# An overflow loop three experts ahead of the end, and the last expert's w2 in four blocks of columns

## Chip, cores and metric

One core of a Trainium2 chip runs the whole kernel. The metric is the time of one execution on the device in microseconds, lower is better.

## What is computed

A transformer block for 256 tokens of width 2048 in float32: modulation from `c`, an attention and retention mixer, then a mixture of experts, and a last RMS norm. What matters here is the end of it:

```python
def hier_moe(h, w_group, b_group, w_router, b_router, w1, w3, w2):
    ...                                   # each token: one group of 4, two of its 8 experts
def block_ffn(args):
    rows, e = args
    xb = hf[rows]
    return (jax.nn.silu(xb @ w1[e]) * (xb @ w3[e])) @ w2[e]
...
x = x + gate_f[:, None, :] * hier_moe(h2, ...)
return rmsnorm(x, norm_final_w)           # x * rsqrt(mean(x*x) + eps) * w
```

There are 32 experts; w1 and w3 are 2048x512 each and w2 is 512x2048, in all 12.6 MB for one expert. 512 pairs of token and expert are spread over them.

## The kernel before

The five engines run programs of their own, written out by hand and tied together by semaphores. Behind the mixer the kernel works through "items". An item is up to 32 token slots (`CAP`) of one expert. The first 32 items are the 32 experts; an expert with more than 32 tokens gets further items, the overflow items, whose number is known only on the chip (`n_over`, at most `OVER` = 15).

Weights pass through a ring of six slots of 2 MB in SBUF. SP issues the loads in order (`expert`, L476): four chunks of w1 and w3 (`w13`, L467), then two halves of w2 (`w2_half`, L472), each as soon as the semaphore `chunk_used` says that the slot's old chunk has been read.

One item on TensorE (`item`, L900) is:

- `hidden(n, (0,))`, the first half of the products with w1 and w3 (L844);
- `add_up(n - 1)`, which scatters the item before to its tokens (L895). `comb` is a matrix of weights, 32 rows of slots for each quarter of columns q, `yg` the gated expert output, quarter q of the 2048 columns on partitions 32q to 32q+31. So its eight products (two blocks b of 128 tokens, four q) use four different row groups of the array;
- `hidden(n, (1,))`, the second half, and `gather(n + 1)` (L857), the tokens of the next item;
- `turn_hidden(n)` (L869), a transposition, and `outputs(n)` (L881), the products with w2. Their q loop is the innermost: the four q write four different groups of 32 columns of the array, into one PSUM bank.

VectorE (`item`, L1548) gates the output with `gate_f` (L1516), adds scattered sums to `xs` in SBUF (L1535), multiplies the hidden values (L1452) and makes `xe` (L1440 to L1444) and `comb` (`weights_of`, L1518). ScalarE (`expert_act`, L1094) applies silu and copies the transposed values.

The order of the items is: 0 and 1 written out, 2 to 30 in a hardware loop (`Fori(2, E - 1)`), then a loop of 15 turns over the overflow items, each behind a test `t < items`, then expert 31 written out. SP, TensorE, ScalarE and VectorE each run such a loop of their own. Two tables, `start_tab` and `key_tab`, tell each item's first slot and key; `tables()` on VectorE (L1473) fills in the places behind 30, with one more entry for the last expert.

After the last item the end of the kernel is serial: `outputs`, `gate_answers`, `add_up` into eight banks, four `add_pair` on VectorE, squares of `xs` on ScalarE (L1118), a root for each b (L1122), and `final_norm(b)` (L1569), whose L1580 multiplies by the inverse root and the norm weights. SP stores the answer in four pieces of 512 KB (L516). `keep_warm` (L580) issues filler products.

Of the kernel before, what the change touches and what calls it, by code (L numbers as in the profile page):

```python
# [12 lines left out]
P = 128  # L13
# [19 lines left out]
EPS = 1e-6  # L33
ROUTE = 960
# [37 lines left out]
def build(nc, x, c, w_ada, b_ada, norm_mix_w, w_in, ret_norm_w, w_out, norm_ffn_w, w_group, b_group,  # L72
          w_router, b_router, w1, w3, w2, norm_final_w, decay, rows_dram, out):
    ctx = ExitStack()
    with ctx:
# [154 lines left out]
        square = buf_g[:, 0:8 * 512].rearrange("p (j n) -> p j n", n=512)  # L230

# [13 lines left out]
        last_add_ps = banks[4:8] + banks[0:4]  # L245
# [95 lines left out]
        out_ready = sem("out_ready")  # L341
# [42 lines left out]
        def _(sp):  # L384
# [117 lines left out]
            with sp.Fori(3, E - 1) as e:  # L502
# [10 lines left out]
            for h in range(4):  # L513
                b, q = h // 2, h % 2
                sp.wait_ge(out_ready, h + 1)
# [58 lines left out]
        def _(pe):  # L574
# [310 lines left out]
            def add_up(n, last_item=False):  # L885
# [4 lines left out]
                for b in range(NB):  # L890
                    if b == 1 and not last_item:
                        pe.wait_ge(added, n * 4 + 2)
                    for q in range(QS):
                        rows = slice(CAP * q, CAP * (q + 1))
                        last = mm((last_add_ps[QS * b + q] if last_item else add_ps[q])[:, :],  # L895
                                  comb[rows, b * P:(b + 1) * P], yg[rows, :], start=True, stop=True)
# [3 lines left out]
            def item(n, warm=(0, 0, 0), last_item=False):  # L900
# [20 lines left out]
            with pe.Fori(2, E - 1) as n:  # L921
# [3 lines left out]
            with pe.Fori(0, OVER) as t:  # L925
                with pe.If(t < items):
                    item(t + (E - 1))
# [6 lines left out]
        def _(act):  # L934
# [168 lines left out]
            with act.Fori(1, E - 1) as n:  # L1103
# [3 lines left out]
            with act.Fori(0, OVER) as t:  # L1107
                with act.If(t < items):
                    expert_act(t + (E - 1))
                act.end_ifs()  # L1110
            expert_act(items + (E - 1))

            for j in range(4):
                act.wait_ge(added, items * 4 + (4 * (E - 1) + j + 1))
                b, q = j // 2, j % 2
                for half in range(2):
                    col = q * 1024 + half * 512
# [507 lines left out]
```

## Time and profile before

| | us |
|---|---|
| three timed runs | 1555.18, 1555.38, 1551.51; median 1555.18 |
| profiled execution | 1553.77 |
| its span | 1552.0 |
| TensorE busy | 1127.3 (73%) |
| VectorE busy | 733.2 (47%) |
| ScalarE busy | 256.4 (17%) |
| DMA, mean over the span | 380 GB/s |

The profile is of one execution. Engines: PE is TensorE's products, PEld its weight loads, DVE is VectorE, ACT is ScalarE, SP issues most DMAs; a "q" behind an engine's name is its sequencer or queue. L844 is line 844 of the kernel. A float32 product leaves two records. In the page's slices each column is a fortieth of the span, 38.8 us.

### The profile page before, as it was taken

How to read it: one execution, taken by the hardware profiler on the slowest of the kernel's cores; microseconds unless marked ns; L12 is line 12 of the kernel's file. 1: busy time of each engine (PE TensorE's matmuls, PEld its weight loads, DVE VectorE, ACT ScalarE, POOL GpSimd, SP SyncE). 2: the span in 40 equal slices, each digit the busy share in tenths (PEclk: the TensorE clock that was granted, in tenths of full speed). 3: DMA queues.
4: the chain of work that ended last, by engine and by line, in shares of the span. 5: the costliest groups of instructions: out<-in, count | busy, mean ns of one | idle time of the engine just before them, and what ended most of it. 6: DMA issues, size and time to landing. Idle time of an engine off the chain costs nothing.

```text
span 1552.0 us, 24210 instructions
## 1 busy us (share of the span) xinstructions
PE 1127.3 (73%) x10106; PEld 727.1 (47%) x10106; DVE 733.2 (47%) x1117; ACT 256.4 (17%) x419; POOL 14.4 (1%) x35
## 2 busy tenths in 40 slices
PE   5669999999999998665666666566566566467545
PEld 2248999999997875232222222222222222223212
DVE  1047787788887945633233233233233234234224
ACT  2034444344434431000000000000000000000001
POOL 2000000000000000000000000000000000000000
PEclk9879999999999998788888788788788878888877
DMA  9999888899999973999999999999999999999993
GB/s 379 422 355 324 303 311 291 295 343 323 345 353 385 349 298 143 394 429 428 429 427 429 429 429 428 429 428 428 429 429 429 428 428 429 429 429 428 429 427 146
DMA packets 112890, 589.14 MB, mean 380 GB/s; under 512 B 8372, under 2 KB 66228, under 8 KB 75208
## 3 DMA queue, kind: packets, MB, share of 16 engines
q1 hardware_dynamic: 112056, 586.03, 93.5%
q10 hardware_dynamic: 784, 2.39, 0.4%
q8 instruction: 38, 0.62, 0.2%
q14 instruction: 12, 0.10, 0.0%
HBM read 586.28 MB, written 2.11 MB: 379 GB/s over the span
## 4 chain that ended last, share of the span: by engine, by line
DMA 49%; PE 41%; DVE 5%; ACT 2%; issue 2%; SPq 1%; DVEq 0%; ACTq 0%
DMA ring<-in_w 43%; PE bank L844 12%; PE bank L651 10%; PE bank L661 8%; DMA ring<-in_w_ada 5%; PE bank L673 4%; DMA ring<-in_w_out 1%; ACT w_hi L961 1%; DVE w_lo L1161 1%; PE bank L580 1%; SPq L469 1%; DVE ring L1200 1%; PE bank L589 1%; PE bank L895 0%; PE bank L881 0%
## 5 line engine op out<-in xcount | busy, mean ns | idle before, releaser
L844 PE MATMUL bank<-ring,c_route 128*32 128x256 f32 x4032 | 316.6, 483 | 238.0 <-DMA ring<-in_w 218.6
L1535 DVE TENSOR_TENSOR xs<-xs,bank 128x512 f32<-128x512 f32 x256 | 158.8, 682 | 452.6 <-PE bank L895 452.6
L844 PEld LDWEIGHTS bank<-ring,c_route 128*32 128x32 f32 x4032 | 163.8, 138 | 413.8 <-issue 369.7
L1161 DVE TENSOR_TENSOR w_lo<-ring,w_hi 128x1024 fp32r<-128x1024 f32 x144 | 176.0, 1225 | 85.5 <-ACT w_hi L961 85.2
L961 ACT CAST w_hi<-ring 128x1024 fp32r<-128x1024 f32 x144 | 150.9, 1050 | 253.1 <-PE bank L651 122.1
L1096 ACT ACTIVATE buf_a<-bank 64x256 f32<-64x256 f32 x32 | 12.1, 378 | 856.7 <-PE bank L844 856.7
L1200 DVE SCALAR_TENSOR_TENSOR ring<-ring,c_act 128x1024 f32<-128x1024 f32 x120 | 153.5, 1279 | 0.0
L651 PE MATMUL bank<-h_hi,w_hi 128*128 128x256 f32 x512 | 148.6, 290 | 5.2 <-DVE w_lo L1161 5.0
L651 PE MATMUL bank<-h_lo,w_hi 128*128 128x256 f32 x512 | 147.1, 287 | 0.0
L651 PE MATMUL bank<-h_hi,w_lo 128*128 128x256 f32 x512 | 147.1, 287 | 0.0
L895 PE MATMUL bank<-buf_a 32*128 32x512 f32 x512 | 74.8, 655 | 90.6 <-DVE xs L1535 79.7
L881 PE MATMUL bank<-ring,buf_a 128*32 128x512 f32 x1024 | 119.8, 596 | 18.2 <-issue 12.1
L661 PE MATMUL bank<-w_hi,h_hi 128*128 128x256 f32 x384 | 110.5, 288 | 0.0
L661 PE MATMUL bank<-w_lo,h_hi 128*128 128x256 f32 x384 | 108.7, 283 | 0.0
L661 PE MATMUL bank<-w_hi,h_lo 128*128 128x256 f32 x384 | 108.6, 283 | 0.0
L651 PEld LDWEIGHTS bank<-h_hi,w_hi 128*128 128x128 f32 x512 | 100.7, 197 | 6.3 <-DVE w_lo L1161 5.4
L651 PEld LDWEIGHTS bank<-h_lo,w_hi 128*128 128x128 f32 x512 | 100.8, 197 | 0.0
L651 PEld LDWEIGHTS bank<-h_hi,w_lo 128*128 128x128 f32 x512 | 100.6, 196 | 0.0
L895 PEld LDWEIGHTS bank<-buf_a 32*128 32x128 f32 x512 | 20.5, 186 | 130.4 <-DVE xs L1535 106.1
L661 PEld LDWEIGHTS bank<-w_hi,h_hi 128*128 128x128 f32 x384 | 73.7, 192 | 1.0 <-issue 0.8
L661 PEld LDWEIGHTS bank<-w_hi,h_lo 128*128 128x128 f32 x384 | 73.7, 192 | 0.2
L661 PEld LDWEIGHTS bank<-w_lo,h_hi 128*128 128x128 f32 x384 | 73.6, 192 | 0.0
(247 smaller groups left out, 985.7 us busy)
## 6 DMA issues: line engine op xcount, KB each, us to landing
ring<-in_w SPq DMA_DIRECT2D x190, 2048.0 KB, 23.0
ring<-in_w_ada SPq DMA_DIRECT2D x48, 2048.0 KB, 8.7
ring<-in_w_in SPq DMA_DIRECT2D x112, 512.0 KB, 6.8
ring<-in_w_out SPq DMA_DIRECT2D x8, 2048.0 KB, 10.3
buf_g<-in_w SPq DMA_DIRECT2D x2, 2048.0 KB, 17.2
buf_a<-in_x SPq DMA_DIRECT2D x1, 2048.0 KB, 16.7
xs<-in_x SPq DMA_DIRECT2D x1, 2048.0 KB, 12.8
out<-buf_b SPq DMA_DIRECT2D x4, 512.0 KB, 2.7
```

The lines of the kernel that those rows point to most:

```text
L469: sp.dma_start(slot_512(j), w13_v[m][:, e, 8 * hf:8 * hf + 8, :].rearrange("p o k n -> p (o k) n")).then_inc(moe_in[j], 16)
L580: mm(bank[:, 0:P], ones[:], ident[:], start=True, stop=True)
L651: last = mm(pair[h][:, 0:T], W[pw][:, qr, col:col + P], H[ph][:, 4 * qr + k, :], start=(qr, k, pw, ph) == (0, 0, 0, 0), stop=(qr, k, pw) = ...
L661: last = mm(pair[b][:, 0:CW], H[ph][:, 4 * qr + k, b * P:(b + 1) * P], W[pw][:, qr, k * CW:(k + 1) * CW], start=(qr, k, pw, ph) == (0, 0, ...
L673: last = mm(pair[b][:, :], mix[ph][:, 8 * hf + 2 * qr + k, b * P:(b + 1) * P], W[pw][:, qr, k * 512:(k + 1) * 512], start=(hf, qr, k, pw, ...
L844: last = mm(h_ps[g:g + CAP, 0:DE // 2], xe[:, 8 * hf + k, :], w[m][:, k, f * (DE // 2):(f + 1) * (DE // 2)], start=hf == 0 and k == 0, sto ...
L881: last = mm(y_ps[CAP * q:CAP * (q + 1), :], ggT[:, 2 * k + hf, :], w[:, k, q * 512:(q + 1) * 512], start=hf == 0 and k == 0, stop=hf == 1 ...
L895: last = mm((last_add_ps[QS * b + q] if last_item else add_ps[q])[:, :], comb[rows, b * P:(b + 1) * P], yg[rows, :], start=True, stop=True)
L961: nc.scalar.copy(w_hi[:, qr, :], quarter(place_of_w(u), qr)).then_inc(w_hi_ready, 1)
L1161: v.tensor_tensor(w_lo[:, qr, :], quarter(place_of_w(u), qr), w_hi[:, qr, :], ALU.subtract).then_inc(w_lo_ready, 1)
L1200: v.scalar_tensor_tensor(out=sum_, in0=slot_2048(n)[:, kk, cols], scalar=c_act[:, k:k + 1], in1=sum_, op0=ALU.mult, op1=ALU.add).then_inc( ...
L1535: last = v.tensor_tensor(piece, piece, ps[(2 * j + half) % len(ps)][:, :], ALU.add)
```

## The change

- The loops over single experts end at item 28 (`BASE` = 29). The overflow loop comes behind item 28; experts 29, 30 and 31 are written out behind it, on all four engines.
- `tables()` has other steps: overflow entries begin at `BASE`, and the last three experts' entries are copied to a place that depends on a register read from `n_over`.
- The last expert's w2 is loaded as eight DMAs of 512 KB, two for each block q of 512 columns, each block with its own semaphore.
- TensorE's last item ends in `tail`: it puts `xs` into PSUM by a product with the identity (`tail_start`), and then, block by block, makes the w2 products of block q, waits for its gate, and adds the scatter products to what is in PSUM.
- VectorE, block by block, gates and then multiplies the sums in PSUM by the norm weights into `xs`. ScalarE takes the squares from PSUM, block by block. One reduction, one root and one reciprocal follow for both b. Then three quarters of the answer are multiplied by the inverse root on VectorE and one on ScalarE, which also issues that quarter's store.

```diff
+LAST = 3
+BASE = E - LAST
...
+        tail_w2 = [ring[:, 4 + q // 2, (q % 2) * D:(q % 2 + 1) * D].rearrange("p (f k n) -> p f k n", f=2, k=2)
+                   for q in range(QS)]
...
-        last_add_ps = banks[4:8] + banks[0:4]
+        tail_y_ps = banks[2:4]
+        tail_ps = [banks[4:6], banks[6:8], banks[0:2], banks[4:6]]
...
-            def expert(n, e, parts=range(4)):
+            def expert(n, e, parts=range(4), last_item=False):
...
-                    w2_half(hf, e)
+                    if last_item:
+                        for q in (2 * hf, 2 * hf + 1):
+                            for f in range(2):
+                                sp.dma_start(tail_w2[q][:, f, :, :], w2_v[:, e, f, :, q * 512:(q + 1) * 512].rearrange(
+                                    "p o k n -> p (o k) n")).then_inc(tail_in[q], 16)
+                    else:
+                        w2_half(hf, e)
...
-            with sp.Fori(3, E - 1) as e:
+            with sp.Fori(3, BASE) as e:
                 expert(e, bass.ds(e, 1))
...
-                    expert(t + (E - 1), bass.ds(e, 1))
+                    expert(t + BASE, bass.ds(e, 1))
                 sp.end_ifs()
-            expert(items + (E - 1), slice(E - 1, E))
...
+            for e in range(BASE, E):
+                expert(items + e, slice(e, e + 1), last_item=e == E - 1)
+            for b, q, ready in ((0, 0, 1), (0, 1, 2), (1, 0, 3)):
+                sp.wait_ge(out_ready[0], ready)
                 sp.dma_start(out[0, b * P:(b + 1) * P, q * 1024:(q + 1) * 1024],
                              answer[:, b, q * 1024:(q + 1) * 1024]).then_inc(stored, 16)
             sp.wait_ge(stored, 64)
...
+            def tail_start(q):
+
+                for b in range(NB):
+                    mm(tail_ps[q][b][:, :], ident[:], xs[:, b, q * 512:(q + 1) * 512], start=True, stop=False)
+
+            def tail(n):
+
+                pe.wait_ge(added, n * 4)
+                tail_start(0)
+                tail_start(1)
+                pe.wait_ge(gT_ready, n + 1)
+                tail_start(2)
+                pe.wait_ge(comb_ready, n + 1)
+                for q in range(QS):
+                    rows = slice(CAP * q, CAP * (q + 1))
+                    if q >= 2:
+                        pe.wait_ge(tail_gated, q - 1)
+                    pe.wait_ge(tail_in[q], 32)
+                    for f in range(2):
+                        for k in range(2):
+                            last = mm(tail_y_ps[q % 2][rows, :], ggT[:, 2 * k + f, :], tail_w2[q][:, f, k, :],
+                                      start=(f, k) == (0, 0), stop=(f, k) == (1, 1))
+                    last.then_inc(tail_y, 1)
+                    pe.wait_ge(tail_gated, q + 1)
+                    for b in range(NB):
+                        mm(tail_ps[q][b][:, :], comb[rows, b * P:(b + 1) * P], yg[rows, :], start=False,
+                           stop=True).then_inc(tail_sum, 1)
+                    if q == 1:
+                        pe.wait_ge(tail_weighted, 2)
+                        pe.wait_ge(tail_sq, 2)
+                        tail_start(3)
...
-                keep_warm(warm[0], gt_ps)
+                keep_warm(warm, gt_ps)
                 turn_hidden(n)
                 pe.wait_ge(yg_ready, n)
-                keep_warm(warm[1], y_ps)
-                outputs(n)
-                keep_warm(warm[2], h_ps)
+                if not last_item:
+                    outputs(n)
...
-            item(items + (E - 1), warm=(6, 2, 6), last_item=True)
-            add_up(items + (E - 1), last_item=True)
+            for e in range(BASE, E - 1):
+                item(items + e)
+            item(items + (E - 1), warm=6, last_item=True)
+            tail(items + (E - 1))
...
+            nc.scalar.activation(warm[:, 0:1], ones[:, 0:1], ACT.Sqrt)
+            for q in range(QS):
+                for b in (1, 0):
+                    if b == 1:
+                        act.wait_ge(tail_sum, NB * (q + 1))
+                    else:
+                        act.wait_ge(tail_weighted, NB * q + 1)
+                    nc.scalar.activation(square[:, 2 * q + b, :], tail_ps[q][b][:, :], ACT.Square,
+                                         accum_out=sumsq[:, b, q:q + 1]).then_inc(tail_sq, 1)
+            act.wait_ge(tail_ms, 1)
+            nc.scalar.activation(rt[:], ms[:], ACT.Sqrt).then_inc(tail_rt, 1)
+            act.wait_ge(tail_rinv, 1)
+            nc.scalar.activation(answer[:, 1, 1024:D], xs[:, 1, 1024:D], ACT.Copy, scale=rinv[:, 1:2]
+                                 ).then_inc(out_ready[1], 1)
+            act.wait_ge(out_ready[1], 1)
+            act.dma_start(out[0, P:2 * P, 1024:D], answer[:, 1, 1024:D]).then_inc(stored, 16)
...
-                step(v.tensor_reduce(item_is, is_item, AX, ALU.add))
...
-                    step(v.tensor_scalar(item_pad, over_cap[:], last_one, None, ALU.subtract))
-                    step(v.tensor_tensor(item_pad, item_pad, item_is, ALU.mult))
-                    step(v.tensor_tensor(dst, dst, item_pad, ALU.add))
-                    step(v.tensor_scalar(dst, dst, last_one, None, ALU.add))
-                step(v.tensor_copy(start_tab[:, E - 1:E + OVER], item_slot[0:1, :]))
-                step(v.tensor_copy(key_tab[:, E - 1:E + OVER], item_key))
+                    step(v.tensor_tensor(dst, dst, over_cap[:], ALU.add))
+                v.tensor_copy(start_tab[:, BASE:BASE + OVER], item_slot[0:1, 0:OVER])
+                step(v.tensor_copy(key_tab[:, BASE:BASE + OVER], item_key[:, 0:OVER]))
+                behind = dve.value_load(n_over[0:1, 0:1], min_val=0, max_val=OVER) + BASE
+                v.tensor_copy(start_tab[:, bass.ds(behind, LAST)], first[0:1, BASE:E])
+                step(v.tensor_copy(key_tab[:, bass.ds(behind, LAST)], e256[:, 0, BASE:E]))
...
+            for q in range(QS):
+                rows = slice(CAP * q, CAP * (q + 1))
+                dve.wait_ge(tail_y, q + 1)
+                v.tensor_tensor(yg[rows, :], tail_y_ps[q % 2][rows, :], gate_f[rows, :], ALU.mult).then_inc(tail_gated, 1)
+                for b in range(NB):
+                    dve.wait_ge(tail_sum, NB * q + b + 1)
+                    if b == 1:
+                        dve.wait_ge(tail_sq, NB * q + 1)
+                    v.tensor_tensor(xs[:, b, q * 512:(q + 1) * 512], tail_ps[q][b][:, :], buf_r[:, q * 512:(q + 1) * 512],
+                                    ALU.mult).then_inc(tail_weighted, 1)
+            dve.wait_ge(tail_sq, NB * QS)
+            step(v.tensor_reduce(ms[:], sumsq[:, :, 0:4], AX, ALU.add))
+            v.tensor_scalar(ms[:], ms[:], 1.0 / D, EPS, ALU.mult, ALU.add).then_inc(tail_ms, 1)
+            dve.wait_ge(tail_rt, 1)
+            v.reciprocal(rinv[:], rt[:]).then_inc(tail_rinv, 1)
...
+            for b, q in ((0, 0), (0, 1), (1, 0)):
+                cols = slice(q * 1024, (q + 1) * 1024)
+                v.tensor_scalar(answer[:, b, cols], xs[:, b, cols], rinv[:, b:b + 1], None, ALU.mult
+                                ).then_inc(out_ready[0], 1)
```

## Rows read from the trace of the kernel before

**Rows 1.** Page: DMA rate, GB/s, in 40 slices of 38.8 us.
```profile
GB/s 379 422 355 324 303 311 291 295 343 323 345 353 385 349 298 143 394 429 428 429 427 429 429 429 428 429 428 428 429 429 429 428 428 429 429 429 428 429 427 146
```
**Rows 2.** One line's instructions: count, duration min/median/max in ns, first and last start.
```profile
L1516 DVE TENSOR_TENSOR buf_a<-bank,buf_mr x32: 691/692/693, 636.0 to 1535.0; 128x512 f32<-128x512 f32 x32
```
**Rows 3.** Chain that ended last, in order of time: start us, us, what.
```profile
1474.79 5.79 PE bank L844 x64
...
1481.01 23.01 DMA ring<-in_w
1504.02 9.19 issue
```
**Rows 4.** Timeline of TensorE (start, us, what, idle ahead and releaser): items 30, 31.
```profile
1494.28 1.92 PE L881 MATMUL bank<-ring,buf_a 128*32 128x512 f32 x16 [0.75 <-DMA ring<-in_w]
...
1513.20 5.29 PE L844 MATMUL bank<-ring,c_route 128*32 128x256 f32 x64 [17.00 <-issue]
```
**Rows 5.** Windows: length, busy of PE, PEld, DVE, ACT, POOL, clock, DMA share, GB/s.
```profile
1518.00:1524.00 6.00, 3.43 (x40) 1.08 (x35) 3.17 (x6) 0.00 (x0) 0.00 (x0) 0.95 0.60 254
...
1530.00:1539.00 9.00, 8.37 (x69) 4.14 (x68) 3.03 (x7) 0.40 (x2) 0.00 (x0) 1.00 0.01 3
```
**Rows 6.** Timeline of item 31: TensorE, and the gate on VectorE.
```profile
1523.20 5.35 PE L844 MATMUL bank<-ring,c_route 128*32 128x256 f32 x64
...
1530.02 0.68 PE L869 MATMUL bank<-ident,buf_a 64*128 64x64 f32 x4
...
1531.27 3.64 PE L881 MATMUL bank<-ring,buf_a 128*32 128x512 f32 x32
...
1534.98 0.69 DVE L1516 TENSOR_TENSOR buf_a<-bank,buf_mr 128x512 f32<-128x512 f32 x1 [4.06 <-PE bank L881]
...
1536.37 2.00 PE L895 MATMUL bank<-buf_a 32*128 32x512 f32 x16
```
**Rows 7.** Timeline: second halves of items 29 and 30, the latter with its scatter.
```profile
1455.21 5.27 PE L844 MATMUL bank<-ring,c_route 128*32 128x256 f32 x64
...
1484.15 1.14 PE L895 MATMUL bank<-buf_a 32*128 32x512 f32 x8 [2.57 <-DVE xs L1535]
...
1485.22 3.66 PE L844 MATMUL bank<-ring,c_route 128*32 128x256 f32 x64
```
**Rows 8.** Timeline of `tables()` and of the first gate behind it (DVEq: from the chain).
```profile
624.41 0.69 DVE L1494 TENSOR_REDUCE route<-buf_mr 128x16 f32<-128x512 f32 x1
...
626.81 0.23 DVE L1502 TENSOR_SCALAR route<-over_cap,route 128x16 f32<-128x16 f32 x1
...
627.77 0.19 DVE L1498 SCALAR_TENSOR_TENSOR route<-route,e 128x32 f32<-128x32 f32 x1
...
635.18 0.32 DVEq L1432
...
636.88 2.09 PE L895 MATMUL bank<-buf_a 32*128 32x512 f32 x8 [10.91 <-DVE buf_a L1516]
```
**Rows 9.** DMA rate, GB/s, in 40 slices of 2 us from 600 to 680.
```profile
GB/s 0 0 0 0 0 8 0 213 418 418 451 430 414 406 422 422 451 442 434 434 418 434 442 180 115 295 442 434 422 434 426 442 434 410 434 434 426 434 426 442
```
**Rows 10.** Timeline: two products of 128x128 by 512 columns.
```profile
620.40 1.98 PE L918 MATMUL bank<-buf_mr,ones 128*128 128x512 f32 x4 [0.55 <-DVE buf_mr L1461]
```
**Rows 11.** Timeline: last square, reduction, last two products of the norm.
```profile
1544.68 0.61 ACT L1118 ACTIVATE buf_g<-xs 128x512 f32<-128x512 f32 x1
...
1545.61 0.15 DVE L1572 TENSOR_REDUCE ms<-sumsq 128x1 f32<-128x4 f32 x1
...
1546.41 2.48 DVE L1580 SCALAR_TENSOR_TENSOR buf_b<-xs,rinv,buf_mr 128x1024 f32<-128x1024 f32 x2
```
**Rows 12.** One line's instructions, as in rows 2.
```profile
L1150 DVE TENSOR_SCALAR buf_b<-buf_a,rinv x2: 1280/1283/1286, 25.6 to 26.8; 128x2048 f32<-128x2048 f32 x2
```
**Rows 13.** Stores: GB/s in 40 slices of 0.3 us from 1540; a window as in rows 5.
```profile
GB/s 0 0 0 0 0 0 0 0 0 0 0 0 0 0 0 0 0 82 382 396 423 410 396 410 437 410 150 0 205 423 423 396 396 423 410 369 437 14 0 0
...
1550.00:1551.00 1.00, 0.00 (x0) 0.00 (x0) 0.00 (x0) 0.00 (x0) 0.00 (x0) 0.50 1.03 422
```

More of the change, by code:

```diff
@@ L340, in build @@
         added = sem("added")
-        out_ready = sem("out_ready")
+        tail_in = [sem(f"tail_in{q}") for q in range(QS)]
+        tail_y = sem("tail_y")
+        tail_gated = sem("tail_gated")
+        tail_sum = sem("tail_sum")
+        tail_weighted = sem("tail_weighted")
+        tail_sq = sem("tail_sq")
+        tail_ms = sem("tail_ms")
+        tail_rt = sem("tail_rt")
+        tail_rinv = sem("tail_rinv")
+        out_ready = [sem(f"out_ready{b}") for b in range(2)]
         stored = sem("stored")
@@ L894, in add_up, with item @@
                         rows = slice(CAP * q, CAP * (q + 1))
-                        last = mm((last_add_ps[QS * b + q] if last_item else add_ps[q])[:, :],
-                                  comb[rows, b * P:(b + 1) * P], yg[rows, :], start=True, stop=True)
+                        last = mm(add_ps[q][:, :], comb[rows, b * P:(b + 1) * P], yg[rows, :], start=True, stop=True)
                         if q % 2 == 1:
                             last.then_inc(add_done, 1)
-            def item(n, warm=(0, 0, 0), last_item=False):
+            def item(n, warm=0, last_item=False):
                 hidden(n, (0,))
@@ L920, in _ @@
             item(1)
-            with pe.Fori(2, E - 1) as n:
+            with pe.Fori(2, BASE) as n:
                 item(n)
@@ L1108, in _ @@
                 with act.If(t < items):
-                    expert_act(t + (E - 1))
+                    expert_act(t + BASE)
                 act.end_ifs()
[L1111 to L1117, printed above, removed]
-                    nc.scalar.activation(square[:, 2 * j + half, :], xs[:, b, col:col + 512], ACT.Square,
-                                         accum_out=sumsq[:, b, 2 * q + half:2 * q + half + 1]).then_inc(sq_done, 1)
-                if q == 1:
-                    act.wait_ge(ms_done, 3 + b)
-                    nc.scalar.activation(rt[:, b:b + 1], ms[:, b:b + 1], ACT.Sqrt).then_inc(rt_done, 1)
+            for e in range(BASE, E):
+                expert_act(items + e)
+            nc.scalar.activation(warm[:, 0:1], ones[:, 0:1], ACT.Sqrt)
[14 more added lines that the diff above has]
+            act.dma_start(out[0, P:2 * P, 1024:D], answer[:, 1, 1024:D]).then_inc(stored, 16)
         @block.vector
@@ L1534, in add_pair @@
                     piece = xs[:, b, col:col + 512]
-                    last = v.tensor_tensor(piece, piece, ps[(2 * j + half) % len(ps)][:, :], ALU.add)
+                    last = v.tensor_tensor(piece, piece, add_ps[(2 * j + half) % 4][:, :], ALU.add)
                 last.then_inc(added, 1)
@@ L1563, in _ @@
                 with dve.If(t < items):
-                    item(t + (E - 1))
+                    item(t + BASE)
                 dve.end_ifs()
-            item(items + (E - 1), last_item=True)
-            gate_answers(items + (E - 1))
-            def final_norm(b):
-                dve.wait_ge(sq_done, NB + 4 * NB + 4 * (b + 1))
-                step(v.tensor_reduce(ms[:, b:b + 1], sumsq[:, b, 0:4], AX, ALU.add))
-                v.tensor_scalar(ms[:, b:b + 1], ms[:, b:b + 1], 1.0 / D, EPS, ALU.mult, ALU.add).then_inc(ms_done, 1)
-                if b == 0:
-                    add_pair(items + (E - 1), 3, last_add_ps)
-                dve.wait_ge(rt_done, 3 + b)
-                step(v.reciprocal(rinv[:, b:b + 1], rt[:, b:b + 1]))
-                for q in range(2):
-                    cols = slice(q * 1024, (q + 1) * 1024)
-                    v.scalar_tensor_tensor(out=answer[:, b, cols], in0=xs[:, b, cols], scalar=rinv[:, b:b + 1],
-                                           in1=buf_r[:, cols], op0=ALU.mult, op1=ALU.mult).then_inc(out_ready, 1)
@@ L1583, in _ @@
[L1583 to L1589 removed]
+            for e in range(BASE, E):
+                item(items + e, last_item=e == E - 1)
+            dve.wait_ge(final_w_in, 16)
+            for q in range(QS):
[4 more added lines that the diff above has]
+                    dve.wait_ge(tail_sum, NB * q + b + 1)
+                    if b == 1:
+                        dve.wait_ge(tail_sq, NB * q + 1)
+                    v.tensor_tensor(xs[:, b, q * 512:(q + 1) * 512], tail_ps[q][b][:, :], buf_r[:, q * 512:(q + 1) * 512],
+                                    ALU.mult).then_inc(tail_weighted, 1)
```

26 lines of the change are left out of this document (8 added, 18 removed).

## Prediction

> **What bounds the kernel now.** I read the page first, its slices and its chain. From slice 17 on the DMA engines move 428 to 429 GB/s, and only the last slice, 38.8 us wide, falls to 146 [rows 1]. So the expert loop is paced by its weights, 12.6 MB per expert. The chain in order of time gives the pace: item 30's first products stand at 1474.79, item 31's chunks are there at 1504.02, 29.4 us from start to start with the hand-over, and a load takes 23.0 from issue to landing, of which 4.9 are its own (2.1 MB at 429) [rows 3]. TensorE is not the bound: in item 30 it works from 1474.79 to 1496.20 and would then wait 8 us for chunks.
>
> The pattern breaks once, behind item 30. The chain has the chunks at 1504.02 and then 9.19 us of "issue": waiting for nothing that the profile shows [rows 3]. The timeline tells what it is. TensorE ends item 30 at 1496.20 and starts item 31 at 1513.20, 17.0 us idle [rows 4]: it runs there through the overflow loop, 15 turns, each skipped. No overflow item exists, for the gate of L1516 runs 32 times, once per expert [rows 2]. The stream of weights ends at 1521.5: from 1518 to 1524 it moves 254 GB/s for 6 us, 1.52 MB, which is 3.6 us at 429 [rows 5]. The span ends 30 us later. That tail is a serial chain of TensorE, VectorE, ScalarE and the stores.
>
> **How I count.** H is the end of item 31's second half of hidden products, A that of the last scatter product. Before, H is 1523.20 + 5.35 = 1528.55 and A is 1536.37 + 2.00 = 1538.4 [rows 6]; the span ends at 1552.0: 23.45 us behind H, 13.6 behind A. Sums go against the profiled execution, 1553.77 us (1.8 around its span). It lies inside the three timed runs, 1.4 below their median of 1555.18.
>
> **Part 1, the overflow loop behind item 28 instead of 30.** TensorE now idles its 17.0 us behind item 28 and begins item 29 9.2 us late. Two things absorb that. First, an item whose chunks are there takes less than the pace: item 31 lasts from 1513.20 to 1534.91 [rows 4, 6], 21.7 us, with 2.3 of filler products in it and without a gather of 1.9, so 21.3. Against 29.4 each item regains 8: item 30 is 1 to 1.5 us late, item 31 not at all. Second, the DMA queue must not run dry meanwhile. The tightest load is item 30's third chunk, which must be moving by about 1472.6 to land in the old pace. Its slot is freed by item 29's second half, 10.4 us behind the item's start of 1454.5 and 3.66 to 5.27 long [rows 7]: 1468.6 to 1470.2. That is a cover of 2.4 to 4 us. SP's own loop is hidden: before, its load went at 1481.01, right behind TensorE's first half (1474.79 + 5.79) [rows 3], so SP waited for the slot and not in its loop. I cost the move at nothing.
>
> Item 31 then starts at 1504.1 in place of 1513.20: -9.1. So started it follows item 30's pattern, second half 10.43 us behind the start (1485.22) and 3.66 long [rows 7], so H is 14.1 behind the start where it was 15.35: another -1.25. Item 29 has 5.27 for that half, so this is 0 to -1.25, and I take 3.66, since item 30's state ahead of the half is the nearer one. H = 1518.2, 10.3 earlier.
>
> **Part 2, the tables.** This stretch is on the chain. VectorE works through `tables()` alone and TensorE waits 10.91 us for the gate behind it [rows 8]; slots come free late, and the stream has its only dent, slices of 2 us at 180, 115 and 295 for some 430, together 3.3 us lost [rows 9]. Removed: L1494, 0.72 with its step, and L1502 to L1505 twice, 0.96 each (626.81 to 627.77), for which one 128x16 operation of about 0.22 stands [rows 8]: -2.2. Added: a register load, of which L1432's read alone is 0.32 and the whole some 0.6, and two small copies at 0.2 [rows 8]: +1.0. Net -1.2, which the stream gains, since the dent is longer; between 0 and -2.2.
>
> **Part 3, the last expert on TensorE.** Here a price is hidden. Before, the four q of a round write four column groups (32 of the array's 128 columns each) side by side: L881's 32 records take 3.64 [rows 6], eight waves of four at 0.427 and 0.2 for the end. The new tail takes one block, and its four products (f, k) all lie on one column group: eight records one behind the other, 3.64 for each block, where all four blocks took 3.64 together. The scatter likewise: L895 has four row groups side by side, 8 records in 1.14, the next kind 1.07 behind their start [rows 7]. A block uses one row group for both b, so four records on end: 1.07 + 0.85 = 1.92. Between the two stands the gate, in the open: 0.07 to VectorE, 0.69 [rows 6], 0.1 back: 0.86. It stays 0.69 on 32 partitions, since its length is in columns. One block: 3.64 + 0.86 + 1.92 = 6.42; four: 25.7.
>
> New are also the products with the identity that put `xs` into PSUM, two per block. The nearest row is L918, the same shape, four records in 1.98 [rows 10]; the next kind follows at 1.9. Blocks 0 to 2 stand ahead of the first w2 product: 12 records at 0.427 and 0.2 for the change, 5.3, with the copy of gT under them. Block 3 stands between blocks 1 and 2: 1.9. Before, the transposition is done some 2.1 us behind H [rows 6], with the filler that stays. So the first block starts at H + 7.4 = 1525.6, and A = 1525.6 + 25.7 + 1.9 = 1553.2.
>
> Are the blocks there? Chunk 4 of item 31 lands at 1513.9, two chunks of 4.9 behind 1504.1, and w2 at the old pace by 1523.7. No row shows the rate of its new runs of 2 KB by themselves. At the old rate they cost nothing, and at half of it the last block comes at 1533.5, where TensorE asks for it at about 1546, and the first at 1518.8, where it asks at 1525.6. So nothing either way: what the blocks were to let start early isn't what is late. VectorE's two products per block (0.69 each) and ScalarE's two squares (0.61 [rows 11]) lie under the next block's 3.64; without that cover they would cost 1.4 a block.
>
> The change of tile shape is in these sums: L895 streams 0.85, yet the next shape starts at 1.07 [rows 7]. The Trainium skill, page "TensorEngine Tiling (Array Packing)", section "Key Properties", says that a change of the tiling mode drains the engine, which speaks against a tail that changes it twice per block. The trace agrees, with 0.21 each; without that rule the sum would be some 1.9 us smaller.
>
> **Part 4, behind the last product.** Two squares from PSUM, 0.1 + 0.61 + 0.61, then 0.3 to the reduction as before, and 0.80 from there to the first product of the norm [rows 11]: A + 2.5. (The table load is ahead now.) Then VectorE has three products by one scalar, 1024 columns each. 2048 took 1.28 [rows 12], and so did 1024 of L1580 [rows 11]; I take 0.75. The fourth is ScalarE's, at most 1.23 by two squares of 512, beside VectorE, which is done at A + 4.7. But now the stores bind. The first is issued at A + 3.3 and its data follow 0.6 later; 2.1 MB at some 415 GB/s [rows 13] are 5.1 us; and the old span ends 0.9 behind the last byte (1551.1). A + 3.9 + 5.1 + 0.9 = A + 9.9, for A + 13.6. Were only the last store to count, 3.1 behind VectorE's last result as before, it would be A + 7.8. I take 9.9, since the old stores show the rate.
>
> **Sum.** H is 10.3 earlier by the loop and 1.2 by the tables. From H to the end 7.4 + 27.6 + 9.9 = 44.9 us stand for 23.45: +21.5. Together +10.0: 1553.77 + 10.0 = 1563.8, +0.6%. Its parts are known to: H 0 to +1.3, tables -1.0 to +1.2, tile changes and hand-overs -2 to +2, stores -2.1 to +1. That gives 1559 to 1569.
>
> **Rivals.**
> *The products overlap.* If the four products of one column group ran together as those of four groups do, and the two of a row group too, a block would cost 1.1 + 0.86 + 1.07, 3.4 less: -13.6, 1550.2, faster. It decides at 2.5 us per block (10.0 over four), from which on the change is no loss. Against it: L881's 32 records take eight waves and not fewer [rows 6], and L918's, on the whole array, go one by one [rows 10]. For it: no row has two products of one group alone. 10%, some 3 us to either side of 1550.
> *TensorE at its lower clock in the tail.* The granted clock is 0.50 in a stretch without products [rows 13], and 1.00 from 1530 to 1539 with 8.37 of 9 us busy [rows 5]. No row has a stretch in which one group works alone. At 1.2 GHz each block's 12 records take 0.427 longer each, 5.1 us, with block 3's start some 22 in all: 1586; for half of the tail 1575. 12%.
> *The move opens a gap.* If the loop or the three items written out behind it hold TensorE 5 us longer than 17.0, the cover of Part 1 is gone and the excess is paid: 1569 to 1574. Item 31, written out already, shows no such pause inside. 6%.
> *Small terms all on one side* (tile changes hidden, stores unhindered, more from the tables): 1556 to 1559. 8%.
>
> **How the numbers follow.** The forecast has the rest, 64%, at 1564. The range may leave out 2 in 10. From 1556 it takes in the small terms and the forecast's own 1559 to 1569, up to 1577 the gap and half of the lower clock; the full lower clock and the overlap stay out. A measurement of this kernel tells about 0.3% (4.7 us) from no change. The first rival lies about that far below, 3.6 us against the profiled execution and 5.0 against the median, so 6 of its 10% count as faster and 4 as within; with 6 of the 8% of small terms within has 10%. Slower: the other 84%.
>
> **What would show it.** Right: the 17 us idle ahead of item 29 and none ahead of item 31, whose first product starts near 1503; in the tail eight records on end per block, 0.427 apart, blocks 6.4 us apart, 8.3 over block 3's start; the last w2 landing 20 us before its product. Wrong: blocks 3 us apart (first rival), records 0.85 apart (second), a dent in the DMA slices near 1472 (third), stores that end 8 us behind the last product. The prediction as a whole falls if the last block's products begin when its weights land.

## Result and the profile after

| | median, us | runs | ratio to before, 95% interval |
|---|---|---|---|
| before | 1553.51 | 5, 1550.88 to 1555.38 | |
| changed | 1567.88 | 5, 1567.53 to 1577.26 | 1.0106 [1.0075, 1.0138] |
| changed, second measurement (`e5_change_again`) | 1567.49 | 10, 1561.68 to 1577.01 | 1.0076 [1.0047, 1.0106] |

The change makes the kernel slower by 13 to 14 us; forecast were 10. Most kernels here, the one before included, have single executions about 10 us longer than their others (of 21 runs of before that were taken beside the first experiments, six lie at 1562.8 to 1564.75), and the first profile of the changed kernel, of 1577.26 us, is one of them. The excess lies ahead of the experts, as windows of TensorE over that stretch show, before and after (columns as in [rows 5]):

```profile
584.00:592.00 8.00, 8.00 (x73) 8.00 (x73) 4.21 (x27) 2.49 (x6) 0.00 (x0) 1.00 0.62 264
```
```profile
584.00:592.00 8.00, 8.00 (x41) 8.00 (x39) 0.99 (x2) 3.32 (x5) 0.00 (x0) 0.50 0.84 360
```

TensorE is busy in both, but it has the lower clock level in the second and does 41 records where it did 73. The profiles of the three other long executions (`e6`, `e7`, `e10`) read 0.50 there too, and those of all executions of usual length 1.00. The edit does not touch that stretch. So I compare stretches by their distance from a mark inside the same profile, and take whole times from medians.

The chain of the changed kernel, first profile, from item 28 on (start, us, what), answers to [rows 3]:

```profile
1432.27 22.36 DMA ring<-in_w
1454.63 9.21 issue
1463.84 5.93 PE bank L864 x64
...
1524.52 6.30 PE bank L864 x64
```

The stall of "issue" has moved: 9.21 us, now ahead of item 29 (9.19 before, ahead of item 31). The idle time itself, in the timeline of TensorE, is the same 17.0 as in [rows 4], and item 31 waits for its chunks and for nothing else, in this profile for those of its second half too:

```profile
1463.84 5.93 PE L864 MATMUL bank<-ring,c_route 128*32 128x256 f32 x64 [17.04 <-issue]
...
1513.48 5.01 PE L864 MATMUL bank<-ring,c_route 128*32 128x256 f32 x64 [6.96 <-DMA ring<-in_w]
...
1524.52 6.30 PE L864 MATMUL bank<-ring,c_route 128*32 128x256 f32 x64 [1.20 <-DMA ring<-in_w]
```

The tail, same kernel, same view, is what [rows 6] was:

```profile
1532.90 5.42 PE L908 MATMUL bank<-xs,ident 128*128 128x512 f32 x12
...
1538.25 3.62 PE L925 MATMUL bank<-ring,buf_a 128*32 128x512 f32 x8
...
1541.97 0.68 DVE L1628 TENSOR_TENSOR buf_a<-bank,buf_mr 32x512 f32<-32x512 f32 x1 [8.78 <-PE bank L925]
1542.71 1.98 PE L930 MATMUL bank<-buf_a 32*128 32x512 f32 x4 [0.84 <-DVE buf_a L1628]
...
1544.62 3.62 PE L925 MATMUL bank<-ring,buf_a 128*32 128x512 f32 x8
...
1550.92 1.98 PE L908 MATMUL bank<-xs,ident 128*128 128x512 f32 x4
...
1563.56 1.98 PE L930 MATMUL bank<-buf_a 32*128 32x512 f32 x4 [0.79 <-DVE buf_a L1628]
```

Eight records of one block take 3.62 us, where 32 of all four took 3.64. The gate stands open with 0.84 (0.86 forecast), the four scatter records take 1.98, and from block to block it is 1544.62 - 1538.25 = 6.37 us (6.42 forecast). The start products ahead of block 0 take 5.35 us to the first w2 product (5.3 forecast). The last product ends at 1565.54 and the span at 1575.5, 9.96 later (9.9 forecast). Behind it the stores run as one block; DMA rate in 40 slices of 0.275 us from 1565, answering to [rows 13]:

```profile
GB/s 0 0 0 0 0 0 0 0 0 0 0 0 0 0 0 0 387 417 357 417 417 402 402 387 402 417 387 417 402 402 432 357 417 432 372 0 0 0 0 0
```

There is no hole like the one of before between its second and third store. The tables, which had the dent of [rows 9], show it smaller: in the same view, 2 us slices, 238, 156, 393 where 180, 115, 295 stood, which is 2.3 us lost at 430 GB/s for 3.3.

```profile
GB/s 0 8 0 0 0 0 0 0 0 0 8 0 147 434 442 410 422 459 401 410 426 463 422 418 459 426 401 434 238 156 393 426 459 406 418 467 418 418 418 459
```

### The profile page after: what moved, and what is told of

Same layout as the page of the kernel before. It is cut to its first block, busy times and chain, and to the rows that moved or that the text cites. A ratio compares the mean times of both kernels' runs of the same rounds, so it can differ in the third digit from the quotient of the medians.

```text
span 1575.5 us, 24174 instructions
## 1 busy us (share of the span) xinstructions
PE 1159.0 (74%) x10106; PEld 743.4 (47%) x10106; DVE 730.8 (46%) x1111; ACT 257.5 (16%) x420; POOL 15.5 (1%) x35
## 4 chain that ended last, share of the span: by engine, by line
DMA 48%; PE 43%; DVE 5%; ACT 2%; issue 2%; SPq 1%; DVEq 0%; ACTq 0%
DMA ring<-in_w 41%; PE bank L864 12%; PE bank L671 11%; PE bank L681 8%; DMA ring<-in_w_ada 5%; PE bank L693 4%; DMA ring<-in_w_out 1%; ACT w_hi L1013 1%; PE bank L925 1%; DVE w_lo L1219 1%; PE bank L817 1%; SPq L483 1%; PE bank L600 1%; DVE ring L1258 1%; PE bank L609 1%
## 5 line engine op out<-in xcount | busy, mean ns | idle before, releaser
L1591 DVE TENSOR_TENSOR xs<-xs,bank 128x512 f32<-128x512 f32 x248 | 153.8, 683 | 441.1 <-PE bank L947 441.1
L901 PE MATMUL bank<-ring,buf_a 128*32 128x512 f32 x992 | 116.2, 596 | 18.1 <-issue 12.0
## 6 DMA issues: line engine op xcount, KB each, us to landing
buf_g<-in_w SPq DMA_DIRECT2D x2, 2048.0 KB, 17.3
xs<-in_x SPq DMA_DIRECT2D x1, 2048.0 KB, 13.2
```

The costliest lines, as they stand in the source:

```text
L901: last = mm(y_ps[CAP * q:CAP * (q + 1), :], ggT[:, 2 * k + hf, :], w[:, k, q * 512:(q + 1) * 512], start=hf == 0 and k == 0, stop=hf == 1 ...
L1591: last = v.tensor_tensor(piece, piece, add_ps[(2 * j + half) % 4][:, :], ALU.add)
```

## Experiments

Two theories stood against each other from the start. One: the loop's stall is absorbed behind item 28 and gives some 10 us, and the tail costs more than that, since a block's w2 products are serial on one column group. The other: the tail hides under the landing of w2, and the move does the damage.

**The loop alone.** The kernel before, with the edits to loops and tables only:

```diff
+LAST = 3
+BASE = E - LAST
...
-            with pe.Fori(2, E - 1) as n:
+            with pe.Fori(2, BASE) as n:
...
-                    item(t + (E - 1))
+                    item(t + BASE)
...
-            item(items + (E - 1), warm=(6, 2, 6), last_item=True)
+            for e in range(BASE, E - 1):
+                item(items + e)
+            item(items + (E - 1), warm=(6, 2, 6), last_item=True)
```

> The kernel before with the overflow loop behind item 28 and the new tables, and the old end of the kernel. Theory (the loop's 17 us are absorbed behind item 28, and all of the loss is in the tail): item 31 starts as its chunks land, 9.1 us earlier, the tables give 1.0, the second half of item 31 between 0 and 1.3; the last w2 lands about 1 us behind the moment at which TensorE wants it. So 1542 to 1544 us, against 1553.5 before. Rival (the move opens a gap in the stream of weights behind item 28, which takes back what it gives): 1549 to 1553, with item 31's first product 5 us or more later than its pace.

Measured: 1544.12 us (6 runs), ratio 0.9906 [0.9871, 0.9941]; once more, 1545.03 us (12 runs), 0.9939 [0.9910, 0.9968].

> The kernel with the overflow loop behind item 28 and the old end once more, unedited, beside the version with the filler. Theory: 1544 us again, second half of item 31 at 5.1 us and 23.5 us from its end to the end of the span. Rival (the first measurement of it was a draw of the runs): 1548 or more.

Both medians lie clearly below before. The timeline of TensorE in the first of the two:

```profile
1454.54 5.95 PE L847 MATMUL bank<-ring,c_route 128*32 128x256 f32 x64 [17.29 <-issue]
...
1504.41 4.92 PE L847 MATMUL bank<-ring,c_route 128*32 128x256 f32 x64 [7.05 <-DMA ring<-in_w]
...
1514.18 5.15 PE L847 MATMUL bank<-ring,c_route 128*32 128x256 f32 x64
```

Item 31 starts at 1504.41, 8.8 us ahead of 1513.20 [rows 4]. Its second half takes 5.15, not 3.66. From its end (1519.33) to the end of the span (1542.9) there are 23.6 us, as before. This part of the change is worth 10.6 and 10.0 us in the two measurements, and it beats both kernels. The profile of the second measurement, one of the long executions, did not repeat the 5.1 us that were expected of the second half:

```profile
1513.88 6.58 PE L847 MATMUL bank<-ring,c_route 128*32 128x256 f32 x64 [7.08 <-DMA ring<-in_w]
...
1525.17 3.66 PE L847 MATMUL bank<-ring,c_route 128*32 128x256 f32 x64
...
1534.51 1.92 PE L884 MATMUL bank<-ring,buf_a 128*32 128x512 f32 x16 [1.04 <-DMA ring<-in_w]
```

The second half takes 3.66 here, but the first takes 6.58 for 4.92, so from the start of the one to the end of the other it is 14.95 us, where the first profile had 14.92. TensorE then waits 1.04 us for the second half of w2, and from the end of the hidden products to the end it is 24.8 us, not 23.5.

**The tail alone.** The changed kernel with the loop back behind item 30:

```diff
-LAST = 3
+LAST = 1
```

> The changed kernel with the overflow loop back behind item 30 (LAST = 1). Theory (the tail costs 21.5 us from H to the end): H as before less 1.0 of the tables, then 44.9 us: 1552 - 1 + 21.5 + 1.8 = 1574 us, and the parts (this, and the loop alone) add up to the whole within 2 us once the second half of item 31 is counted by its own length. Rival (the tail's blocks hide under the landing of w2, and the loss comes from the move): 1556 to 1560.

Measured: 1576.62 us (4 runs), ratio 1.0138 [1.0096, 1.0179], 2.6 above what was expected; its profiled execution took 1575.45. In its chain H is 1529.01 and the span ends at 1573.7, 44.7 us later (44.9 forecast, 23.45 before):

```profile
1523.73 5.28 PE bank L864 x64
...
1561.75 1.99 PE bank L930 x4
```

Against the 1554.69 us of before in the same measurement the tail costs 21.9 and the loop saves 10.6: +11.3 for the parts, +13.2 for the whole as `e5_change_again` measured it against its own before (1554.34). The second theory has fallen twice.

**Column groups side by side.** The change of order that Part 3 of the prediction turns on. VectorE then gates all four blocks in one operation (its part of the edit is not shown), so three of the four gates go with it:

```diff
+                for q in range(QS):
+                    pe.wait_ge(tail_in[q], 32)
+                for f in range(2):
+                    for k in range(2):
+                        for q in range(QS):
+                            last = mm(tail_y_ps[0][CAP * q:CAP * (q + 1), :], ggT[:, 2 * k + f, :], tail_w2[q][:, f, k, :],
+                                      start=(f, k) == (0, 0), stop=(f, k) == (1, 1))
+                last.then_inc(tail_y, 1)
+                pe.wait_ge(tail_gated, 1)
                 for q in range(QS):
...
-                    for f in range(2):
-                        for k in range(2):
-                            last = mm(tail_y_ps[q % 2][rows, :], ggT[:, 2 * k + f, :], tail_w2[q][:, f, k, :],
...
-                    pe.wait_ge(tail_gated, q + 1)
```

> The changed kernel with one thing turned round: the w2 products run q innermost, so that the four column groups work side by side into one bank, and one gate for all four blocks stands behind them; starts, scatter products, squares and norm as in the change. Theory (four products of one column group are serial, 3.64 us per block where all four blocks took 3.64): 3 x 3.6 of products and 3 x 0.8 of gates less, 13.5 us, so 1554 us. Should scatter products of neighbouring blocks, which lie on different row groups, overlap, up to 5 us less still. Rival (the serial cost is in hand-overs and changes of tile shape, not in the products): 3 gates and some changes less, 3 to 5 us: 1563 to 1565.

Measured: 1553.33 us (10 runs), ratio 0.9990 [0.9960, 1.0019]. That is 14.2 less than the change at 1567.49, and no difference from before. Its timeline of TensorE:

```profile
1526.54 3.64 PE L923 MATMUL bank<-ring,buf_a 128*32 128x512 f32 x32
1531.07 1.99 PE L930 MATMUL bank<-buf_a 32*128 32x512 f32 x8 [0.88 <-DVE buf_a L1626]
1534.62 3.46 PE L908 MATMUL bank<-xs,ident 128*128 128x512 f32 x4 [1.56 <-DVE xs L1632]
1538.00 1.99 PE L930 MATMUL bank<-buf_a 32*128 32x512 f32 x8
```

32 records in 3.64 again. The scatter overlaps too: eight records of two neighbouring blocks, on two row groups, take 1.99, as long as four took in the change. From the first w2 product to the last scatter it is 13.45 us where the first profile of the change has 27.29. By the rows, the w2 products give 10.8 of that, the scatter 3.9 and the three gates 2.3; a wait of 1.56 and start products of 3.46 for 1.98 take 3.0 back. Most of what the tail lost by working block by block is this serialism of products. What is left against the loop alone (8 to 9 us) are the start products, two of which run partly at the lower clock (0.79 from 1533 to 1541), and a wait for the banks.

**The last w2 in halves.** In the first profile item 31's second half waited 1.20 us for its fourth chunk and took 6.30 us. I suspected the loads in runs of 2 KB queued behind that chunk.

```diff
-                    if last_item:
...
-                    else:
-                        w2_half(hf, e)
+                    w2_half(hf, e)
...
-                    pe.wait_ge(tail_in[q], 32)
+                    if q == 0:
+                        for f in range(2):
+                            pe.wait_ge(moe_in[4 + f], n * 16 + 16)
...
```

> The changed kernel with the last w2 loaded in two DMAs of 2 MB with runs of 16 KB, as every other expert's, and the tail waiting for both ahead of block 0. Theory (the eight loads in runs of 2 KB, which move 385 GB/s for 429, make item 31's fourth chunk land 1.3 us late, and its second half then wait and run at the lower clock): the second half starts 10.4 us behind the first, with no wait for a load, 1.3 to 4 us in all: 1564 to 1566.6 us. Rival (the lateness comes from the loop's place, not from the loads): 1567.9 as the change, with the same wait of about 1.2 us. In both the landing of w2 by itself costs nothing, as the tail wants it 10 us later.

Measured: 1566.12 us (10 runs), ratio 1.0073 [1.0050, 1.0097]. The time lies at the edge of the theory's range and does not decide. My theory falls by the profiles: the second half here starts without a wait and takes 5.33, but in every other profile with the 2 KB loads it starts without a wait too and takes 5.25 to 5.35. The changed kernel again:

> The changed kernel once more, unedited, for a second profile of it. Theory (H was forecast 2 us too early, because the second half of item 31 runs 5.1 to 5.3 us at a clock partly at its lower level, and the wait of 1.2 us for the fourth chunk in the first profile was a matter of that execution): span 1566, H at 1519.2, no wait ahead of the second half, and 44.7 to 46.5 us from H to the end, the more where a block of the tail falls into the lower clock. Rival (the wait for the fourth chunk belongs to the change, through its loads in runs of 2 KB): the wait of 1 us or more and a second half of 6.3 us again, H near 1521.

```profile
1505.09 5.07 PE L864 MATMUL bank<-ring,c_route 128*32 128x256 f32 x64 [6.90 <-DMA ring<-in_w]
...
1514.92 5.27 PE L864 MATMUL bank<-ring,c_route 128*32 128x256 f32 x64
...
1542.21 3.62 PE L925 MATMUL bank<-ring,buf_a 128*32 128x512 f32 x8
...
1548.52 5.32 PE L925 MATMUL bank<-ring,buf_a 128*32 128x512 f32 x8
1554.63 1.98 PE L930 MATMUL bank<-buf_a 32*128 32x512 f32 x4 [0.79 <-DVE buf_a L1628]
```

The second half follows 9.83 us behind the first, without a wait, so the 1.20 us were a matter of the first profile. What this profile has instead is the last line but one: the fourth block's products take 5.32 us for 3.62. Its windows:

```profile
1540.00:1548.00 8.00, 7.22 (x16) 2.14 (x16) 1.85 (x4) 1.27 (x4) 0.00 (x0) 1.00 0.00 0
1548.00:1555.00 7.00, 6.21 (x11) 1.36 (x10) 1.85 (x3) 1.27 (x4) 0.00 (x0) 0.76 0.00 0
```

The granted clock is 0.76 in that window, a mean of the two levels. In the 8 us ahead of it TensorE was busy for 7.22 at clock 1.00, as it was in the same stretch of the first profile, where nothing fell.

**Thirty turns.** The cover that I had claimed for the loop at its new place, tested with TensorE's loop alone made longer, on the kernel of the loop alone:

```diff
-            with pe.Fori(0, OVER) as t:
+            with pe.Fori(0, 2 * OVER) as t:
```

> The kernel with the overflow loop behind item 28 and the old end, with TensorE's loop at 30 turns in place of 15 (the further ones are skipped too). Theory (the loop is a plain stall of 17 us that the queue of loads covers up to a point, some 2.4 to 4 us beyond the present lateness): TensorE idle 34 us behind item 28, a gap in the stream of weights, and the excess of 13 to 15 us in the time: 1557 to 1559, against 1544.1 with 15 turns. Rival (three items behind the loop absorb any lateness, 8 us each): 1544 to 1547.

Measured: 1554.58 us (9 runs), 10.5 more than with 15 turns. The idle time behind item 28 is 28.18 us, not 34, for 15 further turns cost only 10.9. Timeline, and the DMA rate in slices of 2 us from 1440 to 1520:

```profile
1474.37 5.39 PE L847 MATMUL bank<-ring,c_route 128*32 128x256 f32 x64 [28.18 <-issue]
```
```profile
GB/s 434 418 426 426 434 418 418 451 401 434 426 442 418 426 426 279 25 0 0 0 164 442 426 418 406 352 385 434 451 393 434 451 418 410 434 451 401 426 475 401
```

The stream stands still; summed over the slices 279 to 164 it loses 9.8 us. So of 10.9 us nearly all is paid. The time is below the 1557 to 1559 expected, since the stall grew by 10.9 and not by 17. The rival that the items absorb any lateness has fallen, and so has the size of my cover: about 1 us (10.9 less 9.8), not 2.4 to 4. I had taken the third chunk of item 30 for the tightest load. The first one is tighter: it waits for item 29's first half, and the gap opens there, while that half is still to be done. That the move costs nothing at 17.0 us is in part luck.

**Half of the stores.** Each store writes 512 of its 1024 columns; the other half of the answer is left out.

```diff
-                sp.dma_start(out[0, b * P:(b + 1) * P, q * 1024:(q + 1) * 1024],
-                             answer[:, b, q * 1024:(q + 1) * 1024]).then_inc(stored, 16)
+                sp.dma_start(out[0, b * P:(b + 1) * P, q * 1024:q * 1024 + 512],
+                             answer[:, b, q * 1024:q * 1024 + 512]).then_inc(stored, 16)
...
```

> The changed kernel with each of its four stores cut to the first 512 of its 1024 columns; half of the answer is not stored. Theory (behind the last product the stores bind, 2.1 MB at some 400 GB/s): the end comes 2.1 to 2.6 us earlier, 7.4 to 7.8 behind the last product in place of 9.9: span 1563.6. Rival (the end is VectorE's last product plus one store's latency, whatever its size): 0.6 us at most.

Measured: 1565.51 us (9 runs), 2.0 less than the change. In the profile the last product ends at 1564.77 and the span at 1572.4: 7.6 us for 9.96 (9.9 to 10.0 in the four other profiles with the serial tail). The stores bind.

**Without the start products.** The sums in the end then lack `x`.

```diff
-                for b in range(NB):
-                    mm(tail_ps[q][b][:, :], ident[:], xs[:, b, q * 512:(q + 1) * 512], start=True, stop=False)
+                pass
...
-                        mm(tail_ps[q][b][:, :], comb[rows, b * P:(b + 1) * P], yg[rows, :], start=False,
+                        mm(tail_ps[q][b][:, :], comb[rows, b * P:(b + 1) * P], yg[rows, :], start=True,
```

> The changed kernel without the products with the identity; the sums in the end then lack x, which is what is left out. Theory (these products stand on the path, 5.35 us ahead of block 0 and 1.9 between blocks 1 and 2, less a few tenths of waiting for the copy of gT that then shows): 6.5 to 7.2 us less than the change, 1560.7 to 1561.4. Rival (those ahead of block 0 fill time that TensorE has to wait anyway, for w2 or the copy): 2 us less.

Measured: 1560.19 us (9 runs), 7.3 less than the change, and a little more than the 6.5 to 7.2 expected. From H to the end its profile has 39.65 us where `e5_change_again` has 46.4, 6.75 less. All of them stood on the path; the wait for the copy of gT that then shows is 0.49 us, in the timeline of TensorE:

```profile
1520.78 3.59 PE L924 MATMUL bank<-ring,buf_a 128*32 128x512 f32 x8 [0.49 <-ACT buf_a L1149]
```

**The loop alone, with filler where TensorE waits.**

```diff
+                    if b == 1 and warm:
+                        keep_warm(warm, gt_ps)
                     if b == 1 and not last_item:
                         pe.wait_ge(added, n * 4 + 2)
...
-                add_up(n - 1)
+                add_up(n - 1, warm=9 if last_item else 0)
...
-            item(items + (E - 1), warm=(6, 2, 6), last_item=True)
+            item(items + (E - 1), warm=(6, 2, 3), last_item=True)
```

> The kernel with the overflow loop behind item 28 and the old end, with nine filler products more inside the last item's scatter, where TensorE waits 2.6 us for VectorE's sums, and three fewer between the gate and the last scatter. Theory (item 31's second half runs 5.1 us because the granted clock falls in that wait, and the old filler of 1.6 us behind the w2 products outlasts the gate of 0.86): the second half takes 3.7 us and the last scatter starts 0.7 earlier, together 1.5 to 2.2 us: 1542 us, against 1544.1. Rival (the clock is granted by what happened in the whole item, and the filler changes nothing): 1543.4 to 1544.1, with the second half still above 5 us.

> The version with the filler once more, for a usable profile: the earlier profiled execution took 2159 us over its whole length and tells nothing of the tail, while its seven other runs have a median of 1543.4. Theory (filler in the wait keeps the clock): second half of item 31 at 3.7 us behind a scatter without idle time, last scatter 0.7 us earlier, 21.3 us from H to the end. Rival (the filler keeps nothing): second half at 5.1 us or more, and what is gained is the 0.7 us alone.

Measured: 1543.36 us (median of 7 runs; an eighth took 2160 us over its whole length), ratio 0.9918 [0.9888, 0.9949]; then 1543.93 us (3 runs), 0.9933 [0.9908, 0.9958]. The loop alone gave 1544.12 and 1545.03, so no gain from the filler stands clear of the spread. The second profile says why (TensorE):

```profile
1505.74 4.98 PE L847 MATMUL bank<-ring,c_route 128*32 128x256 f32 x64 [7.06 <-DMA ring<-in_w]
...
1511.72 2.27 PE L583 MATMUL bank<-ident,ones 128*128 128x128 f32 x18
1514.36 1.14 PE L900 MATMUL bank<-buf_a 32*128 32x512 f32 x8 [0.36 <-DVE xs L1541]
1515.50 3.66 PE L847 MATMUL bank<-ring,c_route 128*32 128x256 f32 x64
...
1525.17 1.92 PE L884 MATMUL bank<-ring,buf_a 128*32 128x512 f32 x16 [1.37 <-DMA ring<-in_w]
```

Behind the filler the second half takes 3.66 for 5.15. That figure alone proves little, since `e10_loop_only_again` has it without filler. But there the first half had taken 6.58, and here it took 4.98: in the nine profiles without the filler in which item 31's first half took 4.9 to 5.6, the second took at least 5.15. So the filler most likely kept the clock, by one execution. What it wins is waited off again, 1.37 us, for the second half of w2, and from H to the end it is 24.4 us, not the 21.3 expected. `e10_loop_only_again` waits there too when it comes to that load, 1.04 us. With the loop moved, the last load is the next bound.

## Why the prediction was right in direction and 3 to 4 us short

The direction and the mechanism held. The size was short: 10.0 against 13.2 and 14.4 in the two measurements. By its steps:

- **Part 1, the move at no cost, item 31 9.1 us earlier: held.** From item 28's first product to item 31's it is 97.14 us before and 88.05 to 88.57 in the nine profiles with the loop at its new place and 15 turns, so 8.6 to 9.1 less. Its argument was too generous in one place: the cover of "2.4 to 4 us" is about 1, because the tightest load is not the third chunk of item 30 but the first (`e6_loop_30_turns`). It changed nothing at 17.0 us of idle time.
- **Part 1, second half of item 31 at 3.66 us, -1.25: the term that failed.** It took 5.15 to 5.33 in `e1`, `e3`, `e4`, `e5`, `e7`, `e8`, and first half to end of second was 14.9 to 15.2 us, not 14.1 (17.3 in the first profile, with its wait of 1.20). Where it did take 3.66 (`e6`, `e10`), the first half took 6.54 and 6.58, and the distance was 14.9 all the same. The prediction took item 30's state ahead of the half to be the nearer one; but item 30's first half had taken 5.79 [rows 3], item 29's, with 5.27 behind it [rows 7], had taken 5.05, and item 31's takes 4.92 to 5.15 in these six. That is 1 us of the miss.
- **Part 2, tables 1.2 us shorter: held on VectorE, in the stream only in part.** From the first step of `tables()` to the first scatter it is 15.3 us in the changed kernel (630.62 to 645.88 in its chain) where it was 16.5 (620.34 to 636.88). The chains of before and of `e2_tail_only`, which has the same tables, show what arrives:

```profile
618.68 1.66 DVE buf_mr L1461 x8
...
643.61 4.86 PE bank L844 x64
...
1416.06 6.13 PE bank L844 x64
```
```profile
619.25 1.66 DVE buf_mr L1519 x8
...
642.88 5.59 PE bank L864 x64
...
1416.01 6.52 PE bank L864 x64
```

  Item 1's second half starts 0.73 us earlier and takes 0.73 longer, at a lower mean clock; both end at 648.47. Measured from the operation ahead of `tables()` (the first line of each), item 28 starts 797.38 us later before and 796.76 in `e2_tail_only`, and 796.0 to 796.8 in all eleven profiles with the new tables. So at least 0.6 us arrive, in most profiles 0.6 to 1.0, and this is some 0.4 of the miss.
- **Part 3, the serial blocks: held to 0.05 us for the first block** (6.37 for 6.42; 6.30 and 6.31 for the next two), and shown by `e3_side_by_side`, which turns the order round and gets 14.2 us back for a forecast of 13.5. The first rival is out.
- **Part 3, the blocks of w2 are early enough: held.** They move 382 to 389 GB/s in slices of the first profile, less than the 429 of the other loads; the stream ends at 1534.8, and TensorE starts the first block at 1538.25 and the last at 1559.15.
- **Part 4, A + 9.9, the stores bind: held,** 9.96, and shown by `e7_half_stores`.
- **The rival of the lower clock, 12%, came true for one block out of four.** It costs 1.6 to 1.7 us in `e4`, `e5`, `e7` and `e8` and nothing in the first profile and in `e2_tail_only`. So it is likely in the median of the change, and it was not in the sum.

H to end was 44.9 in the sum and is 44.7 in the first profile and in `e2_tail_only`, and 46.4 in `e5_change_again` (1520.20 to 1566.6) and `e4_w2_halves`. Second half 1.0, tables 0.4, H to end 1.5: 2.9 of the miss. The profiles of `e4` and `e5` are 3.7 and 4.6 us above the forecast, and their other 0.7 and 1.7 lie ahead of `tables()`, whose mark stands at 618.68 before and at 619.42 and 620.37 there. With one profile of before, that part cannot be told from the spread between executions.

## What to carry to other kernels

A loop order that finishes one block of columns after another can undo an array's side-by-side work: before splitting the last load so that its consumers can start early, count how many row or column groups each piece still fills, and whether the load or the engine comes last. A stall that cannot be removed can be moved to where a queue of loads covers it, but the cover is the time until the queue needs the first slot that the stall holds back, not a later one; measure it by making the stall longer. And when one edit holds a gain and a larger loss, run the halves apart: here the loop alone is worth 0.6 to 0.9%, hidden behind a tail that costs 1.4%.

## What the runs showed of the hardware

- A skipped turn of a hardware loop on TensorE costs 0.73 us (15 further turns, 10.9 us), with a body of 98 products (196 records) to jump over. The first 15 turns and what stands around them cost 17.0, so by estimate some 6 us are fixed. The Trainium skill, page "Advanced Engine Details and Errata", section "Control Flow Timing", puts a branch at about 51 ns and a compare-and-branch at about 108 ns; a turn here measures more than four times their sum.
- The granted clock of TensorE fell once inside the serial tail, for the w2 products of one block, in four profiles of six; they took 5.20 to 5.32 us for 3.62. In `e5` the engine had been busy 7.22 of the 8 us ahead of it, with no wait longer than 0.84 us in the tail. Which block it is differs: the third in `e8`, the fourth in `e4`, `e5` and `e7`. Why it falls there was not tried.
- Eight loads of 512 KB in runs of 2 KB, queued behind one another, moved some 385 GB/s, 90% of the 429 of loads of 2 MB in runs of 16 KB. Size and run length changed together, so which of them costs the 10% is open. The Trainium skill, page "DMA: Bandwidth & Descriptors", section "Measured (HBM→SBUF, 128 partitions, SWDGE, issued from GpSimd)", advises at least 1 MiB per DMA for at least 75% of the peak; for loads queued back to back half of that size is enough here.
